# Router transposes moved inside the next row tile's projection, router products batched, in a trunk layer with a hierarchical mixture of experts

## The diff under test

The first half of the last tile's h2 is multiplied by the gain before the tile-by-tile projection begins, and its four transposes are issued behind tile 0's projection. It gets buffers of its own. The transposes of tile i-1 are issued in the middle of tile i's projection, after two of its four steps. The router products of tiles 0 to 2 are no longer issued tile by tile: each pair of a weight slice and a half is one matmul of 384 columns, behind the whole projection, and the last tile has matmuls of its own. ScalarE now copies the last half of the last tile out and then the logits, before it scales the last tile and stores it. The unused output of the squares goes to PSUM banks 0 to 3, since the place of the old dump in SBUF is taken by the new buffers.

```diff
--- before.py
+++ after.py
@@ -109,7 +109,7 @@
         sg = at("sg", [P, FF], f32, 40)
         hid = at("hid", [P, FF], f32, 41)
         hidT = at("hidT", [P, 2, P], f32, 42)
-        dump1 = at("dump1", [P, D], f32, Z + 20)
+        hT3 = [at(f"hT3_{h}", [P, 4, P], f32r, Z + 20 + 2 * h) for h in range(2)]
         y_g = at("y_g", [P, 2, NT, D], f32, Z + 36)

         raw_pre = [at(f"raw_pre{s}", [P, 1024], f32, raw0 + 4 * s) for s in range(SPLIT)]
@@ -125,7 +125,9 @@

             return PP * p + (2 * k if k < 4 else 8 + 2 * (k - 4)) + g

-        bank = [ctx.enter_context(nc.psum_tensor(f"bank{i}", [P, 512], f32)) for i in range(6)]
+        low, mid = [ctx.enter_context(nc.psum_tensor(n, [P, 1024], f32)) for n in ("low", "mid")]
+        bank = [v[:, c:c + 512] for v in (low, mid) for c in (0, 512)]
+        bank += [ctx.enter_context(nc.psum_tensor(f"bank{i}", [P, 512], f32)) for i in (4, 5)]
         wide = ctx.enter_context(nc.psum_tensor("wide", [P, 1024], f32))
         bank += [wide[:, 0:512], wide[:, 512:1024]]

@@ -198,7 +200,15 @@

         def tr_order(n, i, half):

+            if n == 2:
+                return 8 * n + ((7 * half) if i == NT - 1 else 1 + 2 * i + half)
             return 8 * n + (NT * half + i if n == 1 else 2 * i + half)
+
+        def tr_dst(n, i, half, low):
+
+            if n == 2 and i == NT - 1 and half == 0:
+                return hT3[low][:, :, :]
+            return (hT_lo if low else hT_hi)[:, 4 * half:4 * half + 4, i * P:(i + 1) * P]

         def tiles(cols):

@@ -339,7 +349,7 @@
                 if n == 24:
                     sp.wait_ge(pe_steps, STEPS * PRE)
                 if n == 32:
-                    sp.wait_ge(h_ok, 2 * NT)
+                    sp.wait_ge(h_ok, 2 * NT + 1)
                     sp.dma_start(gain[:, :], gains[2].partition_broadcast(P)).then_inc(gain_in, 16)
                     sp.wait_ge(lgT_ps, 1)
                 if n == 33:
@@ -485,13 +495,13 @@

             def squares(n, i):
                 ge(act, sumsq, 4 * n + i)
-                act.activation((dump, dump1, wide)[n][:, :], x[:, i, :], ACT.Square, accum_out=ss[:, 4 * n + i:4 * n + i + 1]).then_inc(sumsq, 1)
+                act.activation((dump, low if i else mid, wide)[n][:, :], x[:, i, :], ACT.Square, accum_out=ss[:, 4 * n + i:4 * n + i + 1]).then_inc(sumsq, 1)

             def tr_evac(n, i, half):

                 m = tr_order(n, i, half)
                 act.wait_ge(tr_ps, m + 1)
-                act.activation(hT_hi[:, 4 * half:4 * half + 4, i * P:(i + 1) * P],
+                act.activation(tr_dst(n, i, half, 0),
                                bank[4 + m % 2][:, :].rearrange("p (k q) -> p k q", k=4), ACT.Copy).then_inc(tr_hi, 1)

             for i in range(NT):
@@ -606,20 +616,19 @@
                 act.wait_ge(h2_ok, i + 1)
                 act.dma_start(h2_d[i * P:(i + 1) * P], h2[:, i, :]).then_inc(h2_st, 16)

-            act.wait_ge(x_add, 5)
-            squares(1, 0)
-            for i in range(NT):
-                if i + 1 < NT:
-                    act.wait_ge(x_add, 6 + i)
-                    squares(1, i + 1)
-                for half in range(2):
-                    tr_evac(2, i, half)
-                if i >= 1:
-                    h2_out(i - 1)
-            h2_out(NT - 1)
-
+            for i in range(NT):
+                act.wait_ge(x_add, NT + 1 + i)
+                squares(1, i)
+                if i == 0:
+                    tr_evac(2, NT - 1, 0)
+                if i < NT - 1:
+                    for half in range(2):
+                        tr_evac(2, i, half)
+                    h2_out(i)
+            tr_evac(2, NT - 1, 1)
             act.wait_ge(lgT_ps, 1)
             act.activation(lgT, bank[7], ACT.Copy).then_inc(lgT_ok, 1)
+            h2_out(NT - 1)
             act.wait_ge(ex_in, 1)
             act.activation(rt[:, 160:176], rt[:, 144:160], ACT.Exp).then_inc(ex_ok, 1)
             act.wait_ge(ex_in, 2)
@@ -691,10 +700,9 @@

             def tr_lo_of(n, i, half):
                 m = tr_order(n, i, half)
-                dst = slice(4 * half, 4 * half + 4), slice(i * P, (i + 1) * P)
                 dve.wait_ge(tr_hi, m + 1)
-                dve.tensor_tensor(hT_lo[:, dst[0], dst[1]], bank[4 + m % 2][:, :].rearrange("p (k q) -> p k q", k=4),
-                                  hT_hi[:, dst[0], dst[1]].bitcast(f32), ALU.subtract).then_inc(tr_lo, 1)
+                dve.tensor_tensor(tr_dst(n, i, half, 1), bank[4 + m % 2][:, :].rearrange("p (k q) -> p k q", k=4),
+                                  tr_dst(n, i, half, 0).bitcast(f32), ALU.subtract).then_inc(tr_lo, 1)

             def norm(n, i, dst):
                 dve.scalar_tensor_tensor(out=dst, in0=x[:, i, :], scalar=rstd[:, 4 * n + i:4 * n + i + 1], in1=gain[:, :] if n else wide[:, :],
@@ -828,15 +836,17 @@
             dve.wait_ge(wr_hi_ok, 1)
             dve.tensor_tensor(wrs[:, :, 64:128], wr[:, :, :], wrs[:, :, 0:64].bitcast(f32), ALU.subtract).then_inc(wr_lo_ok, 1)
             dve.wait_ge(gain_in, 32)
+            dve.wait_ge(x_add, NT)
+            dve.tensor_tensor(h2[:, NT - 1, 0:512], x[:, NT - 1, 0:512], gain[:, 0:512], ALU.mult).then_inc(h_ok, 1)
             for i in range(NT):
                 add_out(1, i)
                 dve.wait_ge(x_add, NT + i + 1)
-                dve.tensor_tensor(h2[:, i, :], x[:, i, :], gain[:, :], ALU.mult).then_inc(h_ok, 1)
-                if i >= 1:
-                    for half in range(2):
-                        tr_lo_of(2, i - 1, half)
-            for half in range(2):
-                tr_lo_of(2, NT - 1, half)
+                c = slice(512 if i == NT - 1 else 0, D)
+                dve.tensor_tensor(h2[:, i, c], x[:, i, c], gain[:, c], ALU.mult).then_inc(h_ok, 1)
+                if i == 0:
+                    tr_lo_of(2, NT - 1, 0)
+                for half in range(2) if i < NT - 1 else (1,):
+                    tr_lo_of(2, i, half)

             def col(a, *dims):
                 n = int(np.prod(dims))
@@ -1215,34 +1225,40 @@
             pe.wait_ge(mul_ok, 12)
             block_T(P_OUT, P_OUT % SPLIT, hT, KT, bank, lambda i: None, between=later_halves)

-            def router(i):
-                pe.wait_ge(tr_lo, 18 + 2 * i)
-                for kt in range(KT):
-                    for h in (hT_hi, hT_lo):
-                        ins = mm(bank[7][:, i * P:(i + 1) * P], wrs[:, kt, :], h[:, kt, i * P:(i + 1) * P],
-                                 kt == 0 and h is hT_hi, kt == KT - 1 and h is hT_lo)
+            def router(i, half):
+
+                whole = slice(0, (NT - 1) * P) if i is None else slice(i * P, (i + 1) * P)
+                for k in range(4):
+                    for low in range(2):
+                        src = tr_dst(2, i, half, low)[:, k, :] if i is not None else (hT_hi, hT_lo)[low][:, 4 * half + k, whole]
+                        ins = mm(bank[7][:, whole], wrs[:, 4 * half + k, :], src, half + k + low == 0, half * k * low == 3)
                 return ins

-            def h2_T(i):
-                pe.wait_ge(h_ok, NT + i + 1)
-                transposes(2, lambda k: h2[:, i, k * P:(k + 1) * P], i)
+            def h2_T(i, halves=(0, 1)):
+                pe.wait_ge(h_ok, NT + 1 if i == NT - 1 and 0 in halves else NT + i + 2)
+                transposes(2, lambda k: h2[:, i, k * P:(k + 1) * P], i, halves)

             piece_ready(PRE - 2)
             for i in range(NT):
                 pe.wait_ge(x_add, i + 1)
+                if i == 2:
+                    pe.wait_ge(sumsq, NT + 1)
                 for q in range(4):
                     if i == 0 and q == 3:
                         piece_ready(PRE - 1)
                     step_T((P_OUT + 4 + q) % SPLIT, q, i, hT, KT, bank)
-                if i >= 1:
-                    h2_T(i - 1)
-                if i == 1:
-                    pe.wait_ge(wr_lo_ok, 1)
-                if i >= 2:
-                    router(i - 2)
-            h2_T(NT - 1)
-            router(NT - 2)
-            router(NT - 1).then_inc(lgT_ps, 1)
+                    if i >= 1 and q == 1:
+                        h2_T(i - 1)
+                if i == 0:
+                    h2_T(NT - 1, (0,))
+            pe.wait_ge(wr_lo_ok, 1)
+            pe.wait_ge(tr_lo, 23)
+            router(None, 0)
+            h2_T(NT - 1, (1,))
+            router(None, 1)
+            router(NT - 1, 0)
+            pe.wait_ge(tr_lo, 24)
+            router(NT - 1, 1).then_inc(lgT_ps, 1)
             pe.wait_ge(lgT_ok, 1)
             for i in range(NT):
                 ins = mm(bank[6][:, i * NR:(i + 1) * NR], lgT[:, i * P:(i + 1) * P], pair64[:, 0:NR], True, True)
```

## The program it belongs to

```python
# SEQ 512, D_MODEL 1024, one layer, float32
x = x + merged @ w_out                     # merged: the two gated attention branches
h2 = rmsnorm(x, ffn_norm_g)
g_prob = softmax(h2 @ w_rg + b_rg)         # 4 groups
g_w, g_top = top_k(g_prob, 1)
e_logits = h2 @ w_re + b_re                # 4 x 8 experts
top_v, top_i = top_k(e_logits of the chosen group, 2)
for the two experts of each row:           # gated MLPs, 1024 -> 2 x 256 -> 1024
    x = x + weight * ((silu(h2 @ w_g) * (h2 @ w_u)) @ w_d)
out = rmsnorm(x, final_norm_g)
```

## The kernel as it stood

| what | value |
| --- | --- |
| median of 3 runs | 666.21 us (663.33 to 668.19) |
| the profiled execution's own time | 665.92 us |
| its span | 664.1 us |
| PE busy | 573.5 us (86%) |
| DVE busy | 227.8 us (34%) |
| ACT busy | 199.7 us (30%) |
| DMA | 161.12 MB, mean 243 GB/s |
| chain that ended last | PE 72%, DMA 14%, DVE 6%, ACT 3% |

### One profiled run, no edit

How to read it: one execution, slowest core, us unless ns; L and a number is a source line. 1 busy time by engine, 2 the same in 40 slices (tenths; PEclk the granted TensorE clock), 3 DMA queues, 4 the chain that set the end, 5 groups by cost and what they waited for, 6 DMA issues and landing times.

```text
span 664.1 us, 7954 instructions
## 1 busy us (share of the span) xinstructions
PE 573.5 (86%) x2912; PEld 365.8 (55%) x2912; DVE 227.8 (34%) x520; ACT 199.7 (30%) x392; POOL 52.5 (8%) x71
## 2 busy tenths in 40 slices
PE   5999999999899999998899957999999977777730
PEld 3778888777576688787788853433333322222200
DVE  4313222445765623363625454111111111111146
ACT  6314322546655626512222430211111111111102
POOL 3300000000000000000000011100010000000045
PEclk9999999999999999998999966999999999999985
DMA  7696233100300342223499396999999999999965
GB/s 280 190 418 227 90 114 101 65 1 0 128 1 1 113 162 106 79 96 126 150 406 363 128 393 215 411 410 409 412 409 410 410 411 410 411 410 411 394 210 221
DMA packets 47332, 161.12 MB, mean 243 GB/s; under 512 B 6545, under 2 KB 7729, under 8 KB 47298
## 3 DMA queue, kind: packets, MB, share of 16 engines
q1 hardware_dynamic: 39506, 137.07, 54.1%
q0 software_dynamic: 5168, 15.21, 6.3%
q10 hardware_dynamic: 2624, 8.39, 3.2%
HBM read 149.61 MB, written 15.24 MB: 248 GB/s over the span
## 4 chain that ended last, share of the span: by engine, by line
PE 72%; DMA 14%; DVE 6%; ACT 3%; issue 2%; POOL 1%; SPq 1%; ACTq 0%; POOLq 0%; DVEq 0%
PE bank L1031 55%; DMA raw<-moe_w 12%; PE wide L1031 11%; PE bank L1143 2%; PE bank L1046 2%; DVE w_lo L690 1%; DMA y_g<-y_d,ismall 1%; DVE hidT L985 1%; PE bank L1299 1%; SPq L351 1%; DVE hid L978 1%; DVE hid L980 1%; ACT sg L639 1%; DMA xg<-h_d,ismall 1%; ACT hT_hi L494 0%
## 5 line engine op out<-in xcount | busy, mean ns | idle before, releaser
L1031 PE MATMUL bank<-raw,xT 128*64 128x512 f32 x512 | 119.1, 606 | 20.5 <-DMA raw<-moe_w 19.3
L690 DVE TENSOR_TENSOR w_lo<-raw_pre,w_hi 128x1024 fp32r<-128x1024 f32 x48 | 58.3, 1224 | 147.8 <-ACT w_hi L484 147.7
L1031 PE MATMUL bank<-w_hi,hT_hi 128*128 128x512 f32 x224 | 90.4, 403 | 2.5 <-issue 1.3
L1031 PEld LDWEIGHTS bank<-raw,xT 128*64 128x64 f32 x512 | 35.6, 139 | 101.0 <-issue 64.2
L484 ACT ACTIVATE w_hi<-raw_pre 128x1024 fp32r<-128x1024 f32 x50 | 52.4, 1058 | 127.8 <-PE bank L1031 93.8
L1031 PE MATMUL bank<-w_lo,hT_hi 128*128 128x512 f32 x224 | 87.9, 392 | 0.0
L1031 PE MATMUL bank<-w_hi,hT_lo 128*128 128x512 f32 x224 | 87.6, 391 | 0.0
L1031 PE MATMUL wide<-raw,hidT 128*64 128x512 f32 x256 | 58.5, 599 | 8.3 <-DVE hidT L985 8.3
L978 DVE TENSOR_TENSOR hid<-bank,sg 128x256 f32<-128x256 f32 x16 | 6.8, 425 | 131.4 <-ACT sg L639 131.4
L1031 PEld LDWEIGHTS bank<-w_hi,hT_hi 128*128 128x128 f32 x224 | 42.3, 189 | 14.2 <-issue 5.7
L1031 PEld LDWEIGHTS bank<-w_hi,hT_lo 128*128 128x128 f32 x224 | 42.3, 189 | 9.2
(11 more groups left out here) (195 smaller groups left out, 710.6 us busy)
## 6 DMA issues: line engine op xcount, KB each, us to landing
raw<-moe_w SPq DMA_DIRECT2D x192, 512.0 KB, 15.6
raw_pre<-pre_w SPq DMA_DIRECT2D x50, 512.0 KB, 3.3
y_d<-y_sb ACTq DMA_DIRECT2D x32, 192.0 KB, 5.8
y_d<-zeros POOLq DMA_DIRECT2D x1, 4608.0 KB, 27.3
x<-x_in SPq DMA_DIRECT2D x4, 512.0 KB, 5.4
biasB<-diag_d SPq DMA_DIRECT2D x1, 2048.0 KB, 25.1
x<-x_in POOLq DMA_DIRECT2D x2, 1024.0 KB, 7.6
h_d<-h ACTq DMA_DIRECT2D x4, 512.0 KB, 8.1
```

The source lines that it names most:

```text
L690: dve.tensor_tensor(w_lo[s][:, :], raw_pre[s][:, :], w_hi[s][:, :].bitcast(f32), ALU.subtract).then_inc(lo_done, 1)
L1031: return pe.matmul(dst, lhsT, rhs, start=first, stop=last)
```

## Measured

Change in run time: -0.49%.

The changed kernel takes 662.5 us against 666.1 us, medians of 21 runs each. The ratio of changed to before is 0.9951, 95% interval 0.9936 to 0.9966, which is 3.3 us less (666.1 x 0.0049; the interval gives 2.3 to 4.3 us). One run of the changed kernel took 3186.86 us, for which nothing on record gives a reason, and is left out of the ratio. Of the profiled executions the span fell from 664.1 to 658.1 us.

The account below looks back on a forecast made before the run. It took one chain through the router's logits to set the time, with the expert pairs behind it bound by DMA. Logits 3.8 us earlier, less 0.4 for the gather, gave 666.2 - 3.4 = 662.8 us, range 660.3 to 665.5.

Parts of the forecast that it names:

- one chain through the logits sets the time: Tile 3's projection to the logits' copy at 384.55 us: everything behind waits, so router savings move the end one for one.
- the stream of weights resumes at full rate only when the first expert pair frees slots: Expert pairs: DMA-bound at 410 GB/s, share 1.03, but just ahead of the resumption the DMA share is 0.54.
- The sum of 3.8 us for the logits: End of the router: logits ready near 380.7 us instead of 384.5, through a shorter projection and tail.
- the last tile's tail, put at 5.0 us: Behind the projection: add 0.70, half multiply 0.7, four transposes 0.44, eight wide products 1.4, last tile's sixteen 1.74 us.
- where 0.4 were forecast: Projection up to tile 3's end: 1.74 us of router products out, twelve transposes (1.31) in, ending about 0.4 us earlier.
- Half of the time of a group of eight: Last tile's tail: four transposes put at 0.44 us, where eight take 0.87.
- The 0.4 us taken off for the gather: Gather (3.42 us) behind the routing: it comes closer to ring pieces waiting for stored rows, costing 0.4 us of gain.
- The reason named, the last store that moves by less: Ahead of the gather: ring pieces wait for the stored rows, whose last store moves by less than the gather.
- The way to the other side: Mid-projection transposes wait for two banks, about 1 us in three tiles; gather sharing queues adds 2 us: 667.5 us.

## Afterwards

### Why the prediction was right, and where some of its steps were off

The forecast was 662.8 us, with a range of 660.3 to 665.5. Measured were 662.5 us, a ratio of 0.9951 (0.9936 to 0.9966), so 3.3 us less than before, where 3.4 were forecast. The main cause of the gain is that the router's logits are ready 3.25 us earlier (24.97 instead of 28.22 us behind the add of tile 0), with the routing done 3.24 us earlier in turn (46.98 instead of 50.22 us), since the weights of the experts resume streaming only then. These two are counted from that add, as are the other times said to be behind it, because the profiled execution of the changed kernel was already 2.1 us ahead there, which is scatter and no effect of the change.

- **That one chain through the logits sets the time: right.** The last weights landed 3.27 us earlier behind the add (270.60 instead of 273.87), as much as the logits gained. That the two agree so closely is in part luck, as this time scatters by 1.4 us between single executions of kernels that hardly differ (told below).
- **That the stream of weights resumes at full rate only when the first expert pair frees slots: wrong in part.** Two pieces held for the end of the routing start the stream again, about 2.6 us of work at 410 GB/s. By then the first pair frees slots, and the DMA share stays at 0.85 to 0.97 until the stream runs in full, some 12 us later. With four more pieces held back to the end of the routing the pair started 0.75 us earlier than in the changed kernel, but the last weights landed 5.7 us later and the kernel took 668.4 us, ratio to before 1.0015 (0.9988 to 1.0042). So the end doesn't follow the start of the first pair alone: when the stream resumes and how much it still has to bring then weigh more. That the start of the pair counts for nothing is not shown. In the six kernels without those pieces held back, the last weights land 222.5 to 224.2 us behind the end of the routing and 223.2 to 224.4 us behind the start of the pair, so both rules fit about equally well.
- **The sum of 3.8 us for the logits: too high by 0.55.** Half of it lies in the last tile's tail, put at 5.0 us, which took 5.28: its four transposes and the 24 products behind them took 3.80 us in the chain (0.66 + 3.14) and not 3.58. The other half lies in the projection: from the add of tile 0 to the add of tile 3 only 0.15 us were saved (19.69 instead of 19.84) where 0.4 were forecast, and 0.19 of what is missing is the first group of four transposes, which took 0.63 us and not 0.44. Half of the time of a group of eight was too little for a group of four.
- **The 0.4 us taken off for the gather: the gather is slower, but no cost of it was seen.** The gather took 4.31 us instead of 3.42, more than feared. Ring pieces filled the queues beside it for 2.0 us, where before the change it was 1.0 us. The reason named, the last store that moves by less, was wrong: with that store ahead of the logits the pieces left 2.1 us earlier, and the gather took 4.51 us. Nor does it come with the earlier logits as such: with the last tile whole they came almost as early (25.25 us), and the gather took 3.37 us. The loss falls on the start of the first pair, and the end, 3.3 us earlier with logits 3.25 us earlier, doesn't show it, as far as single executions can tell.

So one term was 0.55 us too high and the other took 0.4 us off for nothing that was seen. They nearly cancel, and that the forecast of 3.4 us lies so close to the measured 3.3 is luck in that part. The measurement itself leaves 2.3 to 4.3 us open.

The way to the other side, transposes that wait in mid-projection, did not come. Between tile 0 and tile 3 the chain of the changed kernel is TensorE alone, with groups of 0.87 us for eight transposes as before.

Which part of the change brings it: mainly two that need each other. With the transposes put back behind each tile, and the products still batched, the logits come at 29.46 us, later than before the change, and the kernel takes 667.1 us, ratio to before 0.9992 (0.9963 to 1.0022). With the transposes in mid-projection and the products tile by tile they come at 27.20 us, and the kernel takes 664.15 us, ratio 0.9964 (0.9945 to 0.9983). Before the change the chain of the tail ran through ScalarE: the sum of squares, two copies, a scaling, two copies, two scalings, 8.38 us from the last add to the logits. The new place takes tile 2's copies and scaling out of it, and then TensorE is what is left. TensorE had not been far behind, busy for 7.64 of the 8.5 us from 376.0 to 384.5 us, and in line with that the whole change but the batching gives only 1.02 us. Batching shortens TensorE's part, 16 matmuls of 0.173 us each in place of 48 of 0.11. Batching alone only makes all products wait for the last copies, as the run with the transposes put back shows. How much ScalarE's new order of copies and scalings gives by itself, with everything else as before, was not run; TensorE was idle for 0.86 us there, which is an estimate of about the most that it could.

The Trainium skill, page "TensorE: Matmul & The Clock Gate", section "LDWEIGHTS (loading the stationary operand)", puts a weight load at its columns divided by 1.2 GHz, by which 128 columns take an estimated 107 ns. By that, a product of 128 columns is held up by its weight load, and one of 384 is not. The trace agrees: the products of 128 columns start 0.11 us apart and those of 384 columns 0.17 us apart. The record of a single load is longer, 0.19 us, but the loads of the narrow products start 0.11 us apart as well.

The other two parts bring next to nothing. With the last tile whole the logits come 0.28 us later and the kernel takes 662.48 us, ratio 0.9931 (0.9911 to 0.9951); with the last tile's scaling ahead of the logits they come at 25.01 us, and it takes 664.79 us, ratio 0.9945 (0.9919 to 0.9972), both no different from the changed kernel within the intervals.

### What to carry to other kernels

When a stream of weights through a ring fills the rest of a kernel, look for what lets the stream resume after its last gap and for how much it still has to bring then, and count the gain there first. Batching narrow matmuls paid here only once the operands of all of them were ready early, so move the copies first. When two profiles are compared, align them at the last instruction ahead of the change, as the spans of single executions can differ by more than the effect.

### What the runs showed that was not expected

In the kernel with the transposes behind each tile, TensorE did nothing for 3.0 us and then began again, and 0.6 us later the granted clock fell to half: in 378.7 to 381.1 us it was 0.62 and in 381.1 to 383.0 us 0.58, and products of 384 columns started 0.32 us apart instead of 0.17. In the changed kernel, where TensorE paused for only 0.1 us at this place (375.24 to 375.35), the clock stayed at 1.00 up to 381 us. The slower clock cost about 1.6 us, by an estimate: the eight products, four transposes and next three products took 4.02 us (378.71 to 382.73), and with 11 x 0.173 and about 0.5 for the transposes they would have taken 2.4 at full clock. The Trainium skill, page "TensorE: Matmul & The Clock Gate", section "What's actually happening", has two states, 1.2 GHz when cold and 2.4 GHz when busy, and the 0.32 us are the 384 columns at 1.2 GHz; the trace agrees.

The gather is issued by GpSimd and the ring pieces by SyncE. In seven executions the gather took 3.4 to 3.6 us when the pieces filled the queues for at most its first microsecond, or not at all, and 4.3 to 4.5 us when they did so for two. With the queues idle at its start nothing moved in them for its first 1.5 us, which fits that only pieces beside the later part cost something. The Trainium skill, page "DMA: Bandwidth & Descriptors", section "Issuing engines are not separate DMA queues", says that DMAs started by different engines run on the same 16 DMA engines, and the trace agrees. Why the pieces lasted a microsecond longer beside the gather in two of the kernels stays open.

The time at which the last weights landed scattered by 1.4 us (269.79 to 271.20) in three kernels whose routing was done within 0.24 us: the changed one, the one with the last tile whole and the one with the last scaling before the logits. It is later where their first pair started later (46.40, 47.09 and 47.30 us), so a part of it may be the pair and no scatter. Against that stands the kernel with four pieces held back: less the 5.1 us that they take at 410 GB/s, its last weights would have landed at 271.2 us, though its pair started at 46.34 us. A single profile of each can't settle this, and whether a gather faster by 0.9 us would bring anything stays open.
